# Softmax of a sliding-window attention: maximum as bias and row sums on ScalarE, in eight operations per round

### What is the reference?

```python
logits = jnp.einsum('bnqhgd,bnkhd->bnhgqk', qb, kw) * (HEAD_DIM ** -0.5)
logits = jnp.where(valid, logits + bias, NEG_INF)
m = jnp.maximum(jnp.max(logits, axis=-1, keepdims=True), sink)
p = jnp.exp(logits - m)
probs = p / (jnp.sum(p, axis=-1, keepdims=True) + jnp.exp(sink - m))
o = jnp.einsum('bnhgqk,bnkhd->bnqhgd', probs, vw)
```

### Which lines change?

VectorE now leaves the negated maximum (of the logits and the sink) in `small[:, 0, :]`. ScalarE takes the exponential of each of the eight blocks by itself, with that column as bias and with the row sum written to `small[:, 1, n]`, and a ninth operation takes the exponential of the sink columns. VectorE's subtraction over 128 x 1024 and its row sum over 128 x 1024 are gone, and `next_take(0)` stands behind the normalising multiplication.

```diff
                     act.wait_ge(logit_ready, it + 1)
-                    act.activation(S[:], S[:], ACT.Exp).then_inc(exp_ready, 1)
+                    for n in range(8):
+                        act.activation(Slog[:, n, :], Slog[:, n, :], ACT.Exp, bias=small[:, 0, n:n + 1],
+                                       accum_out=small[:, 1, n:n + 1])
+                    act.activation(Ssink, Ssink, ACT.Exp).then_inc(exp_ready, 1)
                     ahead(0)
...
                     dve.tensor_reduce(top, Slog, AX_X, ALU.max)
                     dve.drain()
-                    dve.tensor_scalar(top, top, sink, None, ALU.max)
+                    dve.tensor_scalar(top, top, sink, -1.0, ALU.max, ALU.mult)
                     dve.drain()
-                    dve.tensor_scalar(Ssink, top, sink, -1.0, ALU.subtract, ALU.mult)
-                    dve.tensor_tensor(Slog, Slog, top.unsqueeze(2).to_broadcast([P, 8, WINDOW]), ALU.subtract)\
-                        .then_inc(logit_ready, 1)
-                    next_take(0)
+                    dve.tensor_scalar(Ssink, top, sink, None, ALU.add).then_inc(logit_ready, 1)
 
                     dve.wait_ge(exp_ready, it + 1)
                     row_total, inverse = small[:, 1, :], small[:, 2, :]
-                    dve.tensor_reduce(row_total, Slog, AX_X, ALU.add)
-                    dve.drain()
                     dve.tensor_tensor(row_total, row_total, Ssink, ALU.add)
                     dve.drain()
                     dve.reciprocal(inverse, row_total)
                     dve.drain()
                     dve.tensor_tensor(Slog, Slog, inverse.unsqueeze(2).to_broadcast([P, 8, WINDOW]), ALU.mult)\
                         .then_inc(p_ready, 1)
+                    next_take(0)
```

### Where does the old version spend its time?

How to read it: one execution, slowest core, us unless ns; L and a number is a source line. 1 busy time by engine, 2 the same in 40 slices (tenths; PEclk the granted TensorE clock), 3 DMA queues, 4 the chain that set the end, 5 groups by cost and what they waited for, 6 DMA issues and landing times.

```text
span 2029.6 us, 29219 instructions
## 1 busy us (share of the span) xinstructions
PE 1949.0 (96%) x11226; PEld 1594.5 (79%) x11226; DVE 746.6 (37%) x1134; ACT 677.6 (33%) x904; POOL 870.5 (43%) x407
## 2 busy tenths in 40 slices
PE   7999999989989999999999999999899899999998
PEld 5888888867767788888878888888677678888886
DVE  4222201457665522210162222015677663222102
ACT  5323222443435423232253223224333353232221
POOL 5444444532224544444454444446222254444452
PEclk9999999999999999999999999999999899999999
DMA  4332232221112232233222232323111123322331
GB/s 165 104 103 93 93 114 94 83 84 53 53 60 87 83 103 92 94 101 114 86 93 94 92 103 87 120 93 114 43 53 44 62 74 103 103 91 95 104 102 65
DMA packets 53208, 182.55 MB, mean 90 GB/s; under 512 B 6376, under 2 KB 9480, under 8 KB 53128
## 3 DMA queue, kind: packets, MB, share of 16 engines
q1 hardware_dynamic: 53128, 181.38, 27.2%
HBM read 178.87 MB, written 2.49 MB: 89 GB/s over the span
## 4 chain that ended last, share of the span: by engine, by line
PE 85%; DVE 5%; issue 3%; ACT 2%; POOL 2%; POOLq 2%; DVEq 1%; DMA 0%; SPq 0%; ACTq 0%
PE bank L664 25%; PE bank L665 24%; PE bank L666 24%; PE pair L799 2%; DVE SM L1113 1%; POOLq L369 1%; PE bank L691 1%; POOL WLO L360 1%; PE pair L664 1%; PE pair L666 1%; PE pair L665 1%; PE pair L838 1%; PE bank L684 1%; PE bank L685 1%; DVE TREE_F L1101 1%
## 5 line engine op out<-in xcount | busy, mean ns | idle before, releaser
L360 POOL TENSOR_TENSOR WLO<-RAW,WHI 128x1024 fp32r<-128x1024 f32 (+1 forms) x336 | 795.0, 2385 | 1107.4 <-ACT WHI L417 1107.1
L664 PE MATMUL bank<-HHI,WHI 128*128 128x512 f32 x1616 | 640.0, 396 | 2.2 <-DVE TMP L933 1.0
L665 PE MATMUL bank<-HLO,WHI 128*128 128x512 f32 x1616 | 630.1, 390 | 0.0
L666 PE MATMUL bank<-HHI,WLO 128*128 128x512 f32 x1616 | 629.7, 390 | 0.0
L417 ACT ACTIVATE WHI<-RAW 128x1024 fp32r<-128x1024 f32 (+1 forms) x336 | 337.5, 1037 | 82.9 <-PE bank L666 66.1
L664 PEld LDWEIGHTS bank<-HHI,WHI 128*128 128x128 f32 x1616 | 303.9, 188 | 71.6 <-issue 2.7
L666 PEld LDWEIGHTS bank<-HHI,WLO 128*128 128x128 f32 x1616 | 303.7, 188 | 64.5
L665 PEld LDWEIGHTS bank<-HLO,WHI 128*128 128x128 f32 x1616 | 304.1, 188 | 60.0
L664 PE MATMUL bank<-UHI,WHI 128*128 128x512 f32 x616 | 243.3, 395 | 0.0
L666 PE MATMUL bank<-UHI,WLO 128*128 128x512 f32 x616 | 243.3, 395 | 0.0
L665 PE MATMUL bank<-ULO,WHI 128*128 128x512 f32 x616 | 243.3, 395 | 0.0
(11 more groups left out here) (176 smaller groups left out, 1731.3 us busy)
## 6 DMA issues: line engine op xcount, KB each, us to landing
RAW<-stream SPq DMA_DIRECT2D x336, 512.0 KB, 3.7
X<-xT SPq DMA_DIRECT2D x4, 512.0 KB, 7.5
yT<-X SPq DMA_DIRECT2D x16, 128.0 KB, 1.8
rel_scratch<-SM SPq DMA_DIRECT2D x1, 382.0 KB
mask_sb<-masks SPq DMA_DIRECT2D x1, 256.0 KB, 10.1
bias<-rel_scratch SPq DMA_DIRECT2D x2, 128.0 KB
par<-params SPq DMA_DIRECT2D x1, 60.0 KB, 2.3
par<-sinks SPq DMA_DIRECT2D x2, 2.0 KB, 3.5
```

What stands on the lines that cost most here:

```text
L360: pool.tensor_tensor(WLO[:, n, 0:cols], RAW[:, n, 0:cols], WHI[:, n, 0:cols], ALU.subtract)\
L664: pe.matmul(dst, WHI[:, slot, lhs], rhs_hi, start=first, stop=False)
L665: pe.matmul(dst, WHI[:, slot, lhs], rhs_lo, start=False, stop=False)
L666: ins = pe.matmul(dst, WLO[:, slot, lhs], rhs_hi, start=False, stop=last)
```

### How long did it take before?

| | |
|---|---|
| time, median of three runs | 2034.21 us |
| the profiled execution's own time | 2031.4 us |
| its span, first to last instruction | 2029.6 us |
| TensorE matmul busy | 1949.0 us (96%) |
| VectorE busy | 746.6 us (37%) |
| ScalarE busy | 677.6 us (33%) |
| GpSimd busy | 870.5 us (43%) |
| chain that ended last, by engine | PE 85%, DVE 5%, issue 3%, ACT 2%, POOL 2% |
| granted TensorE clock, mean | 0.990 |

### What happened to the run time?

The edit hardly moved the run time (-0.31%).

The changed kernel takes 2027.32 us (median of eight runs, 2025.66 to 2028.35) against 2033.91 us for the kernel before beside it (2030.0 to 2035.22): a ratio of 0.9969, with a 95% interval from 0.9958 to 0.998, or 4.1 to 8.5 us saved. The profiled execution took 2027.12 us.

What follows compares the result with a forecast made beforehand. TensorE was taken to set the time, pausing 4.6 us over eight rounds for VectorE's masked copy. Ending that pause should gain at most 4.6 us, say 4.2, giving 2030.0 us, range 2028.2 to 2034.0.

Steps and rivals of the forecast that it cites:

- VectorE's chain was the wait: Before the probability transposes (line 857), TensorE waits for VectorE's masked copy (line 1116), ending at 482.48 us in round two.
- the time won on VectorE: In round two the masked copy would run from 479.0 to 480.3 us, 2.2 us earlier than before.
- TensorE can use only its 0.58 us of it ... at most 4.6 us, say 4.2: At the transposes, gain capped by TensorE's idle time, 0.58 us a round over eight rounds; the rest becomes slack.
- the small exponentials: ScalarE's eight 128-element exponentials at about 0.3 us each, 2.6 us with the sink operation, ending near 476.7 us.
- less work and a better order on VectorE: VectorE loses subtraction (1.22 us) and row sum (1.21); the take (0.69) follows the multiplication, at 478.3 us in round two.
- The forecast's way to a slower kernel: ScalarE's exponentials above about 0.57 us each use up 2.2 us; at 0.8, about 2049 us; chance of slower 0.10.

### Why the prediction fell short: the pause was under-priced, and GpSimd was left out

The prediction was 2030.0 us in a range from 2028.2 to 2034.0, by a gain of 4.2 us; measured were 2027.32 us, a ratio of 0.9969 (0.9958 to 0.998). The direction was right, the size was too small and the time lay below the range.

**The main cause of the gain is that TensorE's pause ahead of the transposes of the probabilities is gone.** Before the change TensorE waited there for VectorE, whose masked copy into `SM` came last; it was idle for 0.5 to 0.8 us in each of eight rounds, 4.6 us in all, and after the change not at all. The middle rounds (the second and third of a layer's four) went from 39.6 to 38.9 us in the two traces. This the prediction had right: VectorE's chain was the wait, and the larger part of the time won on VectorE (the masked copy ended 1.6 us earlier, 2.2 were forecast) could only become slack.

**The step that failed: "TensorE can use only its 0.58 us of it ... at most 4.6 us, say 4.2".** The prediction let the gain be the time for which TensorE stands still, and that was right; the term was mis-sized. It priced the pause by the idle time in the profile, 4.6 us in eight rounds. That counts from the modelled end of the last matmul; without a wait the next one starts earlier than that. From the start of that matmul to the start of the transposes are 0.91 us before and 0.23 after in the second round, so the pause cost 0.68 us, where the idle time says 0.52. Read like that, the eight pauses in the trace of before cost 0.67 to 0.93 us each and 5.9 us together, above the cap of 4.6. The medians gained 6.6 us (4.1 to 8.5), and 5.9 lies within that interval. The two traces alone can't size the gain as well: their eight rounds differ by 5.9 us too (321.9 and 316.0), but 0.8 of this is between the last rounds of the layers, which also vary by the fork described below, and outside the rounds the trace after is 1.6 us longer, for a cause that no run shows.

**Mis-sized, but without effect: the small exponentials.** About 0.3 us each was forecast; each came with a second instruction that reads the accumulator and took 0.385 us from start to start. The block ended 0.5 us later than forecast (476.17 + 1.07 = 477.24 against 476.7), and slack took it up.

**Left out: GpSimd, which decided whether any of this paid.** The forecast held that less work and a better order on VectorE were enough. They aren't by themselves. GpSimd's subtraction for the next weights (line 360, 2.4 us) starts about 1 us after ScalarE has finished the exponentials, and the operations with two inputs in SBUF that VectorE began while it ran ended with it or behind it. In the kernel before, second round:

```profile
477.16 2.39 POOL L360 TENSOR_TENSOR WLO<-RAW,WHI 128x1024 fp32r<-128x1024 f32 x1 [9.54 <-ACT WHI L417]
```

The subtraction ended at 479.55 and the addition of the sink began at 479.53: the row sum, which didn't wait, had filled that time. With `next_take(0)` (which takes a finished projection out of PSUM) alone moved behind the multiplication, the addition ran into the subtraction (2.09 us instead of 0.17) and the kernel became slower, ratio 1.0019. With the new softmax and the take left in place, the multiplication ran into it (3.00 us instead of 1.23), ratio 1.001. With both, as in the change, the normalising multiplication starts at 476.72 and the subtraction at 477.20: VectorE is first by 0.48 us and GpSimd waits, 3.02 us instead of 2.39. As far as the forecast goes that was luck: it had no term for GpSimd. The next operation with two SBUF inputs, the first on `KE`, then waits for GpSimd's end at 480.22 and takes 0.82 us instead of 0.41. Neither costs anything there: the middle rounds take 38.9 us, as they do in the kernels below that have neither wait.

That this is the cause and not only a companion was shown both ways. With ScalarE's rounding of the weights (line 417), and so GpSimd's subtraction, moved behind the copies of the transposed probabilities, either half of the change alone gave the whole gain: 0.9966 with the take moved and the old softmax, 0.9967 with the new softmax and the take in place. With the full change and the subtraction moved forward into VectorE's chain, the pause was back, with 7.8 us of idle time, and the ratio was 1.0017. So the exponentials with bias and row sum aren't needed for this gain; together with the moved take they brought VectorE's multiplication in front of GpSimd's subtraction. The later rounding alone, with softmax and take of before, wasn't tried. The trace of before leaves it little to win: the addition waited for the subtraction only in the first round of each layer, where it took 0.35 and 0.42 us instead of 0.17, which makes some 0.4 us in all by estimate.

The rule behind it stands in the Trainium skill, on the page "SBUF — State Buffer", section "Who interferes with whom": a VectorE instruction with two SBUF inputs contends with a GpSimd instruction that reads SBUF, and whichever issues first blocks the other. The traces agree, in both orders: 2.09 and 3.00 us where GpSimd was first, GpSimd's 3.02 us where VectorE was. The same section holds that a VectorE instruction with at most one SBUF input, outside the two-port modes, doesn't contend; the row sum took 1.21 us beside GpSimd's subtraction and the take, which reads one input from PSUM, 0.69, their usual lengths.

The forecast's way to a slower kernel, small exponentials dear enough to eat the slack, is half borne out: with four more ScalarE operations in each round the time was that of before (2033.0 us, ratio 0.9997). But in the traces half of that loss, 3.9 of 7.7 us in the eight rounds, came in the last rounds of the two layers, most of it with a lower granted clock (0.96 over each of them, 1.00 in the changed kernel) and not with the pause.

### What carries over to other kernels?

Before a VectorE chain is shortened, look at what GpSimd runs beside it: an operation with two SBUF inputs that now arrives earlier can fall into a GpSimd operation that it used to miss, and then a shorter chain brings nothing or makes the kernel slower (1.001 and 1.0019 here). Look then at moving the GpSimd operation, by moving what releases it: here that and the moved take gave the whole gain with the softmax as it was (0.9966). And price a pause of TensorE from start to start of its matmuls, not by the idle time.

### What was not expected of the hardware?

The last round of a layer has a fork. There GpSimd adds the squares and goes straight on to the next subtraction, just as VectorE starts to multiply `KE` and then `QE` (two tiles of the recurrence) by gate factors, operations with two inputs in SBUF. In the trace of the kernel before, the two start within 0.02 us of each other, and go either way. The last round of the first layer, VectorE and GpSimd:

```profile
571.38 0.41 DVE L1102 TENSOR_TENSOR KE<-KE,TREE_F 128x256 f32<-128x256 f32 x1
571.72 1.51 DVE L1103 TENSOR_TENSOR QE<-QE,TREE_F 128x256 f32<-128x256 f32 x1
```

```profile
571.37 1.57 POOL L394 TENSOR_TENSOR RP<-RP,SQ 128x512 f32<-128x512 f32 x1
```

The last round of the second layer:

```profile
1571.62 1.56 DVE L1102 TENSOR_TENSOR KE<-KE,TREE_F 128x256 f32<-128x256 f32 x1
1573.10 2.57 DVE L1103 TENSOR_TENSOR QE<-QE,TREE_F 128x256 f32<-128x256 f32 x1
```

```profile
1571.60 1.29 POOL L394 TENSOR_TENSOR RP<-RP,SQ 128x512 f32<-128x512 f32 x1
```

In the first, `KE` passes and only `QE` waits, for the end of the sum of squares; in the second, `KE` waits for that and `QE` for the subtraction behind it. That puts `QE`'s end 2.2 us later in the round (1575.67 - 1548.36 against 573.23 - 548.12). TensorE stands still meanwhile, and its granted clock fell afterwards, as a table of that stretch in windows of 4 us shows (the clock stands behind the busy times):

```profile
1572.00:1576.00 4.00, 1.71 (x15) 1.13 (x17) 3.91 (x3) 0.00 (x0) 3.38 (x2) 0.98 0.40 131
1576.00:1580.00 4.00, 4.00 (x41) 3.18 (x39) 1.91 (x5) 0.00 (x0) 0.00 (x0) 0.59 0.41 133
```

A mean of 0.59 means that most of these 4 us ran at the lower level, 1.2 GHz. The round took 42.12 us instead of 38.45. In the trace of the changed kernel both last rounds went the second way, but the clock stayed at 1.00 and they took 39.9 us. With the rounding moved late, where there is no pause either, each trace goes once each way, at a clock of 1.00 throughout: 37.7 us the first way and 39.9 the second. So the fork alone is worth 2.2 us a round, and of the 42.12 us an estimated 1.5 came with the lower clock (42.12 - 39.9, less the pause of 0.7). Over the eight traces, one of each kernel, last rounds took from 37.7 to 42.7 us, and this is a likely source of the spread between the runs of one kernel (2030.0 to 2035.2 us before), which no run shows; why the clock falls in some of these rounds wasn't tried, nor was a kernel without the fork.
